# Weights of the short blocks asked for ahead, and the DeltaNet chain rewritten around plain keys

## The edit

The weights of the short blocks 9 to 14 get slots of their own in the room of x_all, and are asked for at block 3; those of 15 to 18 use the four spare slots, those of 19 and 20 the ordinary ring. The SyncE queue alone sends rows and triangles (ScalarE issued some of them before). The jobs tri 4 to 7 move up by one block, and vn 3 moves from block 14 to block 19. In the chunk loop the products X'RK and X'(bv) of each chunk go away; in their place stand MT = X'KG, made ahead of the state, and KS = K times the state, with VN = KS scaled by a column less bv. The last chunk's QK is multiplied by X once ("pt7"). One half of z5 shrinks from a 128 x 64 product of 128 rows to 64 rows by 32 columns, and z6 is written the other way round. Three of the nine early MLP slots are no longer early.

```diff
-    (14, 0): ("vn", 3), (15, 0): ("tri", 4), (16, 0): ("tri", 5), (17, 0): ("tri", 6), (18, 0): ("tri", 7), (21, 1): ("qsum", 0),
+    (14, 0): ("tri", 4), (15, 0): ("tri", 5), (16, 0): ("tri", 6), (17, 0): ("tri", 7), (19, 0): ("vn", 3), (21, 1): ("qsum", 0),
...
-    (4, 2): ("spv", 0),
+    (4, 0): ("pt7", 0), (4, 2): ("spv", 0),
...
-IN_45 = {("tri", i): k for k, i in enumerate((0, 1, 3, 4, 6))}
+IN_45 = {("tri", i): k for k, i in enumerate((0, 1, 3, 5, 7))}
...
-SPARE = {12: 0, 13: 1, 14: 2, 15: 3, 19: 0, 20: 2}
-ROUND = [n for n in range(NBLK) if n not in SPARE]
+AHEAD = {9: 0, 10: 1, 11: 2, 12: 3, 13: 4, 14: 5}
+SPARE = {15: 0, 16: 1, 17: 2, 18: 3}
+ROUND = [n for n in range(NBLK) if n not in SPARE and n not in AHEAD]
...
+        ahead_b = place("ahead_b", [P, len(AHEAD), KT, P], at)
...
-        slot_at = [RING_A + 16384 + 4096 * i for i in range(3)] + [CK_AT + 4096 * i for i in range(4)] + [NAT_PLACE + 4096 * i for i in range(2)]
+        slot_at = [RING_A + 16384 + 4096 * i for i in range(3)] + [ACT_AT + 24576] + [NAT_PLACE + 4096 * i for i in range(2)]
         EARLY = len(slot_at)
-        slot_at += [ACT_AT + 4096 * i for i in range(12)] + [X_AT + 4096 * i for i in range(4)] + [XT_AT + 4096 * i for i in range(4)]
+        slot_at += [ACT_AT + 4096 * i for i in range(6)] + [CK_AT + 4096 * i for i in range(4)]
+        BEHIND_CHUNKS = len(slot_at)
+        slot_at += [ACT_AT + 4096 * i for i in range(7, 12)] + [X_AT + 4096 * i for i in range(4)] + [XT_AT + 4096 * i for i in range(4)]
...
             for n in range(NBLK):
-                while asked < NBLK and slot_before(asked) <= n:
-                    load_weight(asked, win[asked])
+                while asked < NBLK and (asked in AHEAD or slot_before(asked) <= n):
+                    if asked not in AHEAD:
+                        load_weight(asked, win[asked])
                     asked += 1
+                if n == 3:
+
+                    sp.wait_ge(lo_ready, 6)
+                    sp.wait_ge(sq_ready, 3)
+                    for m in AHEAD:
+                        sp.dma_start(ahead_b[:, AHEAD[m]], win[m]).then_inc(ahead_in, 16)
...
-                    if name in ("kn", "vn") and n < CQ0 - 1:
+                    if name in ("kn", "vn"):
                         send_rows(sp, name, i)
-                    if name == "tri" and n < CQ0 - 1:
+                    if name == "tri":
                         send_triangles(sp, i)
...
-                for g in range(3):
-                    name, i = AUX.get((n - 1, g), (None, 0))
-                    if name == "vn" and n >= CQ0:
-                        send_rows(act, name, i)
-                    if name == "tri" and n >= CQ0:
-                        send_triangles(act, i)
...
             def new_values(c):
-                dve.wait_ge(u_made, c + 1)
+                if c == 0:
+                    return
+                dve.wait_ge(ks_made, c)
+                dve.wait_ge(g_in[c % 4], chunk_in(c))
                 if c >= 2:
                     dve.wait_ge(s_made, c - 1)
-                dve.tensor_copy(VN[c % 2][:, :, :], heads(5)).then_inc(vn_ready, 1)
+                for h in range(H):
+                    last = dve.scalar_tensor_tensor(VN[c % 2][:, h, :], heads(5)[:, h, :], eN[:, c, 8 + h:9 + h], bv_g[:, c % 4, h, :],
+                                                    ALU.mult, ALU.subtract)
+                last.then_inc(vn_ready, 1)
...
+                if name == "pt7":
+                    pe.wait_ge(x6_ready, NT)
+                    pe.wait_ge(aux_taken, taken(("qk7", 0)))
+                    for h in range(H):
+                        last = pe.matmul(heads(7)[:, h, :], X4[:, (NT - 1) * H + h, :], QKT[:, h, :], start=True, stop=True)
...
-                    last = pe.matmul(PS[:, b + 1, 64 * h:64 * h + 64], Y5[s][:, h, :], halves(XT4[:, c * H + h, :], 1), start=True, stop=True)
+                    last = pe.matmul(PS[64:128, b + 1, 32 * h:32 * h + 32], Y5[s][64:128, h, 64:128], XT4[64:128, c * H + h, 96:128],
+                                     start=True, stop=True)
...
-                    last = pe.matmul(heads(4)[:, h, :], RK[c % 2][:, h, :], XT4[:, c * H + h, :], start=True, stop=True)
-                last.then_inc(wt_made, 1)
-
-            def u(c):
-
-                pe.wait_ge(g_in[c % 4], chunk_in(c))
+                    last = pe.matmul(heads(4)[:, h, :], X4[:, c * H + h, :], KG[c % 2][:, h, :], start=True, stop=True)
+                last.then_inc(mt_made, 1)
+
+            def ks(c):
+
+                if c == 0:
+                    return
+                pe.wait_ge(s_ready, c)
+                if c >= 2:
+                    pe.wait_ge(vn_ready, c - 1)
+                for h in range(H):
+                    last = pe.matmul(heads(5)[:, h, :], ckT[:, h, chunk(c)], ST[:, h, :], start=True, stop=True)
+                last.then_inc(ks_made, 1)
+
+            def state(c):
+                pe.wait_ge(mt_ready, c + 1)
                 if c:
                     pe.wait_ge(vn_ready, c)
+                    pe.wait_ge(s_ready, c)
+                else:
+                    pe.wait_ge(g_in[0], chunk_in(0))
                 for h in range(H):
-                    last = pe.matmul(heads(5)[:, h, :], XT4[:, c * H + h, :], bv_g[:, c % 4, h, :], start=(h == 0), stop=(c == 0),
-                                     skip_group_check=True)
-                pe.wait_ge(wt_ready, c + 1)
-                if c:
-                    pe.wait_ge(s_ready, c)
-                    for h in range(H):
-                        last = pe.matmul(heads(5)[:, h, :], WT[c % 2][:, h, :], ST[:, h, :], start=False, stop=True, skip_group_check=True)
-                last.then_inc(u_made, 1)
...
-                    last = pe.matmul(heads(6)[:, h, :], KG[c % 2][:, h, :], VN[c % 2][:, h, :], start=True, stop=True)
+                    last = pe.matmul(heads(6)[:, h, :], MT[c % 2][:, h, :], VN[c % 2][:, h, :] if c else bv_g[:, 0, h, :], start=True, stop=True)
```

More of the change, by code:

```diff
@@ L284, in hymba_share @@
         LT0 = place("LT0", [P, 2, H, P], WO_TAIL)
-        RK, KG, WT, VN, Y5, Y6 = (pair(s) for s in ("RK", "KG", "WT", "VN", "Y5_", "Y6_"))
+        at += 4096
+        KG, MT, VN, Y5, Y6 = (pair(s) for s in ("KG", "MT", "VN", "Y5_", "Y6_"))
         ST, QKT, QG, DEC7, SS = (place(s, [P, H, P], at + 2048 * i) for i, s in enumerate(("ST", "QKT", "QG", "DEC7", "SS")))
@@ L316, in hymba_share @@
         raw_in, spare_in = [sem(f"raw_in{i}") for i in range(3)], [sem(f"spare_in{i}") for i in range(4)]
+        ahead_in = sem("ahead_in")
         first_split, w_hi_done, w_lo_done, pool_copied = sem("first_split"), sem("w_hi_done"), sem("w_lo_done"), sem("pool_copied")
@@ L335, in hymba_share @@
         state_in, xo_in, wo_in = sem("state_in"), sem("xo_in"), sem("wo_in")
-        y_zero, rk_ready, kg_ready = sem("y_zero"), sem("rk_ready"), sem("kg_ready")
+        y_zero, kg_ready = sem("y_zero"), sem("kg_ready")
         y5_made, y5_ready, z5_made, x5_ready, y6_made, y6_ready, z6_made, x6_ready = (sem(s) for s in (
             "y5_made", "y5_ready", "z5_made", "x5_ready", "y6_made", "y6_ready", "z6_made", "x6_ready"))
-        wt_made, wt_ready, u_made, vn_ready, s_made, s_ready = (sem(s) for s in (
-            "wt_made", "wt_ready", "u_made", "vn_ready", "s_made", "s_ready"))
+        mt_made, mt_ready, ks_made, vn_ready, s_made, s_ready = (sem(s) for s in (
+            "mt_made", "mt_ready", "ks_made", "vn_ready", "s_made", "s_ready"))
         pv_made, pv_added = sem("pv_made"), sem("pv_added")
@@ L413, in weight @@
             hi, lo = hi_a[n % 2][:, :, :], lo_a[n % 2][:, :, :]
+            if n in AHEAD:
+                return ahead_b[:, AHEAD[n]], hi, lo, ahead_in, 16 * len(AHEAD)
             if n in SPARE:
@@ L560, in load_mlp @@
                     sp.dma_start(raw_c[j % N_RAW][:, :], wdn[f]).then_inc(mlp_in[j % N_RAW], 16)
-            for j in range(3):
+            for j in range(4):
                 load_mlp(j)
@@ L577, in _ @@
             sp.dma_start(xo_t[:, :, :], xT[2][:, :, own_cols(NO)]).then_inc(xo_in, 16)
-            for j in range(3, 7):
-                load_mlp(j)
             sp.wait_ge(prod_ready, 1)
-            for j in range(7, EARLY):
+            for j in range(4, EARLY):
                 load_mlp(j)
             sp.wait_ge(x6_ready, NT)
-            sp.wait_ge(rk_ready, NT)
             sp.wait_ge(kg_ready, NT)
-            sp.wait_ge(u_made, NT)
-            for j in range(EARLY, EARLY + 6):
+            sp.wait_ge(vn_ready, NT - 1)
+            for j in range(EARLY, BEHIND_CHUNKS):
                 load_mlp(j)
@@ L595, in _ @@
             sp.wait_ge(s_made, NT)
-            for j in range(EARLY + 6, len(STREAM)):
+            for j in range(BEHIND_CHUNKS, len(STREAM)):
                 load_mlp(j)
@@ L692, in _, with scaled_keys @@
             pool.memset(OT[:, :, SC:NO], 0.0).then_inc(y_zero, 1)
-            def scaled_rk(c):
+            def scaled_keys(c):
```

(65 more changed lines are left out.)

## The program it belongs to

```python
def gdn_chunked(q, k, v, g, beta, s0):
    ...
    a = jnp.eye(C) + jnp.where(strict, bt[..., :, None] * kk * decay, 0.0)
    rhs = jnp.concatenate([v * bt[..., None], k * (bt * jnp.exp(gc))[..., None]], axis=-1)
    sol = lax.linalg.triangular_solve(a, rhs, left_side=True, lower=True, unit_diagonal=True)
    u, w = sol[..., :DV_B], sol[..., DV_B:]
    ...
    def step(S, xs):
        u_n, w_n, qk_n, qg_n, kg_n, gl_n = xs
        v_new = u_n - jnp.einsum('bhcd,bhde->bhce', w_n, S)
        o = jnp.einsum('bhcd,bhde->bhce', qg_n, S) + jnp.einsum('bhcs,bhse->bhce', qk_n, v_new)
        S = S * gl_n[..., None, None] + jnp.einsum('bhcd,bhce->bhde', kg_n, v_new)
        return S, o
    ...
```

## Where the time went without the edit

| what | us |
|---|---|
| median of 3 runs | 521.27 |
| lowest, highest | 519.55, 521.38 |
| profiled execution, its own time | 523.18 |
| its span, slowest core (core 3) | 521.4 |
| spans of the 8 cores | 503.2 to 521.4 |
| TensorE busy in the span | 480.7 (92%) |
| VectorE, ScalarE, GpSimd busy | 203.8, 145.3, 103.4 |
| mean granted clock of core 3 | 0.972 |

### Its profile

One profiled execution on the slowest core, in us unless ns is written; L12 is line 12 of the kernel. 1 busy time (PEld: TensorE's weight loads), 2 busy tenths in 40 slices (PEclk: granted clock), 3 DMA queues, 4 the chain that ended last, 5 costly groups with the idle time before them and its releaser, 6 DMA issues.

```text
span 521.4 us, 8591 instructions; the slowest of 8 cores (503.2 to 521.4 us)
## 1 busy us (share of the span) xinstructions
PE 480.7 (92%) x3612; PEld 465.4 (89%) x3612; DVE 203.8 (39%) x440; ACT 145.3 (28%) x319; POOL 103.4 (20%) x98
## 2 busy tenths in 40 slices
PE   0899999999949699999999999969899999999996
PEld 0679999999949699999899899959899999999996
DVE  1797865664912037566501323723432000000003
ACT  1974643636345421202120242112111100000001
POOL 4001100000003643211115365266900000000000
PEclk9999999999989899999999996988999999999999
DMA  7704133303886341110344881376999999991001
GB/s 208 243 7 157 45 83 79 99 21 82 224 282 181 83 122 40 41 42 0 111 92 115 229 247 41 82 202 200 307 314 338 333 328 323 335 383 47 1 1 42
DMA packets 57192, 79.65 MB, mean 153 GB/s; under 512 B 15922, under 2 KB 41666, under 8 KB 56770
## 3 DMA queue, kind: packets, MB, share of 16 engines
q1 hardware_dynamic: 48274, 71.22, 44.7%
q0 software_dynamic: 1536, 4.21, 3.0%
q10 hardware_dynamic: 7344, 3.67, 2.3%
HBM read 70.13 MB, written 8.97 MB: 152 GB/s over the span
## 4 chain that ended last, share of the span: by engine, by line
PE 83%; DVE 4%; ACT 4%; another core or an unknown queue 3%; issue 2%; DMA 2%; ACTq 1%; SPq 0%; DVEq 0%
PE PS L1741 11%; PE PS L1746 11%; PE PS L1580 11%; PE PS L1581 11%; PE PS L1585 11%; PE PS L1678 3%; PE PS L1663 2%; DMA x_all<-xT 2%; PE PS L1444 2%; PE PS L1639 2%; PE PS L1614 2%; DVE act_lo L1025 2%; PE PS L1648 1%; PE PS L1473 1%
## 5 line engine op out<-in xcount | busy, mean ns | idle before, releaser
L1580 PE MATMUL PS<-act_hi,hi_a 128*128 128x342 f32 x360 | 117.0, 329 | 3.1 <-ACT hi_a L771 3.1
L1581 PE MATMUL PS<-act_lo,hi_a 128*128 128x342 f32 x360 | 114.6, 323 | 0.0
L1580 PEld LDWEIGHTS PS<-act_hi,hi_a 128*128 128x128 f32 x360 | 68.9, 191 | 3.5 <-DVE zs L1079 3.3
L1581 PEld LDWEIGHTS PS<-act_lo,hi_a 128*128 128x128 f32 x360 | 68.8, 191 | 0.1
L1585 PE MATMUL PS<-act_hi,lo_a 128*128 128x342 f32 x360 | 64.2, 320 | 0.0
L1741 PE MATMUL PS<-a_t,raw_c 128*128 128x130 f32 x512 | 59.1, 275 | 0.0
L1746 PE MATMUL PS<-u_t,raw_c 128*128 128x130 f32 x512 | 58.8, 275 | 0.0
L1585 PEld LDWEIGHTS PS<-act_hi,lo_a 128*128 128x128 f32 x360 | 58.3, 189 | 0.0
L1741 PEld LDWEIGHTS PS<-a_t,raw_c 128*128 128x128 f32 x512 | 58.2, 190 | 0.0
L1746 PEld LDWEIGHTS PS<-u_t,raw_c 128*128 128x128 f32 x512 | 58.0, 191 | 0.0
L1388 DVE SCALAR_TENSOR_TENSOR z_t<-PS,rs_t 128x390 f32<-128x390 f32 (+1 forms) x11 | 6.1, 552 | 100.8 <-PE PS L1741 93.8
(11 more groups left out here) (306 smaller groups left out, 754.5 us busy)
## 6 DMA issues: line engine op xcount, KB each, us to landing
raw_c<-wup SPq DMA_DIRECT2D x32, 512.0 KB, 15.1
raw_c<-wdn SPq DMA_DIRECT2D x32, 512.0 KB, 15.2
raw_a<-win SPq DMA_DIRECT2D x23, 512.0 KB
x_all<-xT SPq DMA_DIRECT2D x3, 1368.0 KB, 16.7
wo_t<-wo SPq DMA_DIRECT2D x8, 512.0 KB, 9.8
spare_a<-win SPq DMA_DIRECT2D x6, 512.0 KB, 8.2
kn_d<-nat SPq DMA_DIRECT2D x4, 512.0 KB, 4.5
lt_d<-lt_t ACTq DMA_DIRECT2D x8, 256.0 KB
```

Source lines behind the costliest of these rows:

```text
L1580: pe.matmul(out, hi[:, k, :], act_hi[:, g, k], start=(k == 0), stop=False)
L1581: pe.matmul(out, hi[:, k, :], act_lo[:, g, k], start=False, stop=False)
```

## On the chip

New time over old: 1.0142, so slower.

The changed kernel takes 527.22 us (median of 5; 526.11 to 529.09) against 521.27 us before (median of 5; 518.35 to 535.63): ratio 1.0142, 95% interval 1.0100 to 1.0184. It is slower by 1 to 1.8%; 503 us had been forecast, and 513 at most.

What follows compares the result with a forecast made beforehand. TensorE was taken to bound the kernel, busy 480.7 of 521.4 us. The sum was 521.3 - 10 (short blocks) - 8 (chunk loop) = 503 us, between 494 and 513.

Steps and rivals of the forecast that it cites:

- 10 us to win in the short blocks: Between 130 and 182 us: 11.8 us of TensorE idle time and about 5 us of lower clock to win; gain about 10 us.
- 8 us in the chunk loop: Chunk loop: 11 us less from products removed, about 3 us back for VectorE operations and handoffs; gain about 8 us.
- The change frees block 21's split sooner.: Short blocks: block 21's weights split earlier, where a wait of 3.1 us went back to their high part.
- The stall expected at the triangles: Short blocks: seven weight loads queue on SyncE ahead of sends, so 3 to 5 us stay at tri 2 to tri 4.
- products removed count in full: Chunk loop: TensorE is busy almost throughout, so removed products shorten it by their whole time, 11 us.
- my terms 9.7, 3 and -1.2: Chunk loop: X'bv goes, 9.7 us; the shrunken half of z5 gives perhaps 3; pt7 adds about 1.2.
- the longer chain through VectorE: Chunk loop: VN becomes four VectorE operations instead of one copy, and fewer products hide handoffs; about 3 us back.
- The other side: Queued sends hold up every triangle, loop clock falls from short waits, MLP starts short of weights: about 525 us; slower 0.04.
- The MLP: MLP keeps its products; loads begin with three tiles fewer in hand, but no wait expected.

## Afterwards

### Why the prediction was wrong

The prediction was 503 us: 10 us to win in the short blocks, 8 us in the chunk loop, none lost elsewhere. Measured was 527.2 us, ratio 1.0142 (1.0100 to 1.0184). The main cause of the slowdown is GpSimd's order of work ahead of block 21: TensorE waits 15.6 us there (15.0 to 16.4 us on the eight cores), and the stretch from the last short block to the chunk loop grows from 119.0 to 131.7 us. With the low part of block 21's weights and eight gathers put ahead of the copy that waits, and otherwise only one late wait of GpSimd added, the kernel took 513.1 us, ratio to before 0.9827 (0.9712 to 0.9942). What was left between that and the forecast is the chunk loop, which gained nothing where 8 us were forecast.

- **"The change frees block 21's split sooner."** This is the step that failed first. It is true of the high part, made by ScalarE: ready at 162.3 us, and the old wait of 3.1 us for it is gone. The low part is made by GpSimd, and I never read what stands ahead of it in GpSimd's program: a copy into the room from which vn's rows leave, and the gathers of cache_lf. Moving vn 3 from block 14 to block 19 moved the release of that copy from 164.1 to 171.0 us, and with it 10 us of gathers that until then had been over before block 21 began. At the same time block 21 began at 166.2 instead of 178.5 us, so TensorE wanted the low part that much sooner. With the gathers alone moved away, the wait was 5.6 us in the slowest core. vn 3 was not moved back by itself. An estimate from the two traces: with the copy at 164.1 us as before, the gathers would have ended at 175.0 and the low part at 177.4, and TensorE, out of other work at 169.0, would still have waited about 8 us. The Trainium skill, "TensorE: Matmul & The Clock Gate", section "Architectural detail: the array is 16× 32×32, not 1× 128×128", calls GpSimd strict FIFO (first in, first out) for each of its cores; the trace agrees, as the low part, whose input was ready at 162.3 us, started only at 182.2, behind the copy and the gathers.
- **The short blocks themselves, 10 us.** The direction was right: with weights there and sends off ScalarE the waits of 7.0 and 3.1 us went, and the blocks take 34.5 us instead of 39.8 on average, 8.7 us less between the two slowest cores. The stall expected at the triangles, 3 to 5 us, was 2.1 us on the slowest core. The gain was then more than taken back at block 21. With GpSimd's order altered as above, the short blocks and the stretch behind them took 149.1 us together on average, 9.7 less than the 158.8 before: the forecast 10 us were there once that step was mended.
- **The chunk loop, "products removed count in full", 8 us.** This step failed too. At the full clock the products that went are worth 6.2 us (56 instructions net at 0.89 us for eight) and 2.5 us of z5 (eight times 0.89 less 0.58 us), 8.7 us against the 11 that I took from busy times at a mixed clock (my terms 9.7, 3 and -1.2 in fact add up to 11.5). But the loop did not shorten: 85.9 before, 87.2 us after. Idle time in it grew by only 1 us (6.3 to 7.3), where I had set 3 us for the longer chain through VectorE. The granted clock fell from 0.949 to 0.844. Its lower level, 1.2 GHz, is half the upper one, so the time lost to it is about the missing share of the clock times the loop's length, an estimate: 4.4 us lost before (0.051 of 85.9) and 13.6 after (0.156 of 87.2), so 9.2 us more, against 8.7 us of products saved. With the new loop alone in the kernel before, the time was 522.6 beside 520.5 us and the loop's clock 0.855. With the removed product X'(bv) put back as dead work, read by nothing, the clock was 0.930 and the loop 86.1 us, no longer than without it. In the kernel with GpSimd's order altered the same dead product raised the clock from 0.861 to 0.916 and the loop from 84.8 to 87.2 us, by a third of its 7.1 us.
- **The other side.** I named a lower clock in the loop as part of the way to 525 us, but tied it to more short waits and to queued sends. The waits hardly grew; here fewer and smaller products were enough, and no core's TensorE waited for triangles for more than 2.3 us in all. That the time measured, 527 us, lies near that 525 is luck, since its main cause, GpSimd's order, stood neither in the sum nor in that rival. The Trainium skill says in the same page, section "Part 1: The HAM clock gate (the "warmup" mystery)", "What's actually happening", that "the default state is throttled, and activity releases the throttle". The runs agree in that work added to the loop raised its clock, from 0.844 to 0.930. But stretches that the profile counts as fully busy (6.00 of 6.00 us) also ran at 0.50, so a busy TensorE in the profile is no proof of the upper level.
- **The MLP.** Right: three early tiles fewer cost nothing; it takes 116.1 to 116.2 us on every core of both kernels, and no wait for weights is there.

What stays open is the size of each part of the change in the short blocks (the early weights, the sends and the jobs' new places were not tried singly), and which products keep the clock up and which don't: only X'(bv) was put back. Before the low stretches TensorE worked on one-column decode products and products of 64 or 32 columns (L1499, L1504, L1619), but that they are the cause was not tried.

### What to carry to other kernels

When a job moves, follow every buffer that it releases into the program of each engine that waits for it, and list all that stands behind that wait in the same engine's order; an engine with 20% busy time can still hold the busiest one. Where the granted clock in a stretch is already below 1, busy time there is not work: price removed products at the full clock's spacing, and allow for part of the saving coming back as a lower clock, as it did here. A product put back as dead work tells the two apart in one run, read from the mean of the cores and not from one of them.

### What the runs showed of the hardware that was not expected

64 matrix instructions of dead work in a loop of 650 raised its mean granted clock from 0.844 to 0.930 (from 0.861 to 0.916 in the kernel with GpSimd's order altered). In the kernel's time they could not be measured, and the mean span of a core grew by 1.5 and 0.8 us, for 7.1 us of products at the full clock. The clock of the loop also differs between the cores of one execution of the same program: 0.74 to 0.94 with GpSimd's order altered, with the loop between 79.2 and 92.7 us at 650 or 651 matrix instructions each. There the slowest core of the kernel is the one with the lowest clock in its loop, not one with more work.
